# Hybrid layer on 8 cores: when the first eight weight units of the second ring may be fetched

## Chip, cores and metric

One Trainium2 chip, all 8 cores, one launch. Each core computes 64 of the 512 tokens (its own chunk) and recomputes what it needs of the 448 before. The metric is the device time in microseconds of the slowest core; the cores exchange nothing, so each runs for itself and shares only the memory behind it.

## The reference, cut to what matters

```
xn = rms_norm(h) ; p = xn @ W_in                       # one projection for the groups A, B, C
y_a = chunked attention (own chunk + 8 before, clipped relative bias)
y_b = RWKV-7 time mixing (token shift, decay, state update), 16 heads of 64 = 8 pairs
y_c = sliding-window attention with sinks
h += concat[y_a, y_b, y_c] @ W_out                     # 2048 x 2048
h += cross_attention(rms_norm(h), rms_norm(mem))       # 4 heads, 256 memory tokens
h += relu(rms_norm(h) @ W1)**2 @ W2                    # 2048 x 8192, 8192 x 2048
out = rms_norm(h)
```

All weights are float32 and pass through each core once.

## The kernel before

**Two kinds of weights.** The projections of K and V for all 512 tokens are computed with split operands: activations and weights are each divided into a high and a low part (`act_hi`, `act_lo`, 16 k-tiles of 512 tokens each; `w_hi`, `w_lo`), and three matmuls (L1213 to L1215, helper `split_mm`) replace one. Their weights come in 104 split units (`w_raw`, 256 KB each, `N_SPLIT` = 104): 24 for the first projections of group A, 16 for its V, and then 8 for each of the 8 pairs of heads of group B. Everything else (W_out, cross attention, W1, W2, the own chunk's projections) uses plain matmuls with a 64-token tile as the stationary operand and comes as 176 stream units of 1 MB each, numbered k = 0 to 175, in ring slots of 128 x 2048 floats.

**The rings.** `ring_slots` gives each stream unit its slot. Ring A has 4 slots and serves units 0 to 21. Units 22 to 29 (`K_B` = 22, `RING_B` = 8) are the first in the eight slots of ring B. Ring B lies over `act_hi` and `act_lo`: slot i of 0 to 3 over quarter i of `act_hi`, slot 4+i over quarter i of `act_lo`. So nothing may be loaded there until the last split matmuls have read the quarter. They are filled in the order slot 0, 4, 1, 5, 2, 6, 3, 7. Unit 30 begins ring C (slot `ring_c0`), units 31 and 32 reuse ring A, unit 33 reuses the slot of unit 22, and so on; from then on each unit waits for `unit_used` of the one that was in its slot. Units 39 to 43 open five more slots of ring C once the last pair's elementwise work is done.

**Stages.** Group B is worked off in stages of 24 positions (loop over `t` in each engine's program). Stage t does the split matmuls of pair t (8 split units, t < 8), the elementwise part and small matmuls of pair t-1 (`elem_stage`), and the state chain of pair t-2 (`chain_stage`). This text calls them stage 0 to 10 by t. Stage 7 has the last split matmuls. In its positions 14 to 23 stage t also has `level_t` (L1452) and `level_x` (L1460), each 64 matmuls of 32 x 32, and `corner_t`, `corner_x` (L1467, L1475), 32 each. Stage 8 has the same small matmuls for pair 7 and, in place of split matmuls, `output_first`: the products with W_out of stream units 20 to 27, unit 20+i at positions 3i and 3i+1 (helper `to_h`, L1586). Stage 9 uses units 28 to 31 and stage 10 units 32 to 35 for the memory keys and values (`mem_part`, L1608). Then come the rest of W_out, cross attention and, from unit 48 on, the MLP: 128 units, 4 matmuls of 128 x 512 each (L1750, L1586).

**Order of the transfers.** SyncE issues all split and stream units from one program, in a fixed order (`split_unit`, `stream_unit`). After the last split unit come units 22 to 175. SyncE stands still at each wait, so a wait holds back everything behind it. The wait in question is on `w_used`, which TensorE raises by one at the end of each split unit; units 97 to 104 are those of stage 7. At each start of a stage (position 0 of `elem_stage`) TensorE runs L1495 and L1496 once; these mark the stages in the trace. On core 1 stage 6 begins at 464.2 us, stage 7 at 513.5, stage 8 at 572.3, stage 9 at 622.1, and stage 10 ends at 695.3.

Of the kernel before, what the change touches and what calls it, by code (L numbers as in the profile page):

```python
# [42 lines left out]
UNITS = 8  # L43
# [9 lines left out]
N_SPLIT = N_PAIR + UNITS * PAIRS  # L53
# [6 lines left out]
RING_A, RING_B, RING_C = 4, 8, 7  # L60
# [30 lines left out]
def own_after(n):  # L91

    if n < N_AK1:
        return range(0, 3 if n == N_AK1 - 1 else 0)
    if n < N_AV:
        k = 3 + (n - N_AK1) // 2
        return range(k, k + (n - N_AK1) % 2)
    if n < N_AV + 12:
        return range(7 + n - N_AV, 8 + n - N_AV)
    return range(OWN_UNITS - 1, OWN_UNITS if n == N_PAIR - 1 else OWN_UNITS - 1)  # L100


def ring_slots():


    slot_a, slot_b, slot_c = 0, RING_A, RING_A + RING_B
    joins = {K_WO: [slot_a], K_WO + 1: [slot_a + 1], K_B: [slot_b + i for i in (0, 4, 1, 5, 2, 6, 3, 7)],
             K_C0: [slot_c], K_C: [slot_c + 1 + i for i in range(5)], K_C1: [slot_c + 6], K_A23: [slot_a + 2, slot_a + 3]}
    turn, slots, before, nth, last, count = [], [], [], [], {}, {}
    for k in range(K_ALL):  # L110
        if k < K_WO:
            s = slot_a + k % RING_A
        else:
            turn = joins.get(k, []) + turn
            s = turn.pop(0)
            turn.append(s)
        if k == K_WO:
            last = {}
        slots.append(s)
        before.append(last.get(s))  # L120
        last[s] = k
        count[s] = count.get(s, 0) + 1
        nth.append(count[s])
    return slots, before, nth


RING_SLOT, RING_BEFORE, RING_NTH = ring_slots()
# [15 lines left out]
def hybrid_layer(nc, x_turned, mem_turned, x_own, gains, w_split_in, w_lora, w_stream, pair_prm, lora_up, g_up, g_tail,  # L143
                 lora_mu, g_mu, a_bias_in, c_bias_in, sinks, norm_final, out):
    top = ExitStack()
    with top:
# [194 lines left out]
        def split_is_lora(n):  # L341
            return n < N_AK1 and n % 2 == 0

        def unit_width(n):
            return LORA_W if split_is_lora(n) else UNIT_W
# [17 lines left out]
        def ring(k):  # L363
            slot = RING_SLOT[k]
            if slot < RING_A:
                return ring_a[:, slot, :]
            if slot < RING_A + RING_B:
                return ring_b[:, slot - RING_A, :]
            i = slot - RING_A - RING_B
            if i == 0:  # L370
                return ring_c0[:, :]
            return ring_c[:, i - 1, :] if i < RING_C - 1 else ring_c1[:, :]
# [25 lines left out]
        @block.sync  # L398
        def _(sp):
            def split_unit(n):  # L400
                if n >= RAW:
                    sp.wait_ge(s["w_split"], n - RAW + 1)
                src = w_lora[n // 2] if split_is_lora(n) else w_split_in[n // 2 if n < N_AK1 else n - UNITS]
                sp.dma_start(w_raw[:, n % RAW, 0:unit_width(n)], src).then_inc(w_landed[n % RAW], 16)

            def stream_unit(k):
                before = RING_BEFORE[k]
                if before is not None:
                    sp.wait_ge(s["unit_used"], before + 1)
                    if before < OWN_FIRST:  # L410
                        sp.wait_ge(s["prev_done"], before + 1)
                elif k == K_WO:

                    sp.wait_ge(s["o_mm"], 2)
                elif k == K_WO + 1:

                    sp.wait_ge(s["mem_summed"], 1)
                elif K_B <= k < K_B + RING_B:

                    sp.wait_ge(s["w_used"], N_SPLIT - UNITS + 2 * ((RING_SLOT[k] - RING_A) % 4 + 1))  # L420
                elif k == K_C0:

                    sp.wait_ge(s["za_mm"], PAIRS)
                elif K_C <= k < K_C + 5:

                    sp.wait_ge(s["xT_ev"], PAIRS)
                    sp.wait_ge(s["y_mm"], PAIRS - 1)
                elif k == K_C1:

                    sp.wait_ge(s["y_mm"], PAIRS)  # L430
                elif k >= K_A23:

                    sp.wait_ge(s["unit_used"], K_MEMV + 4)
                sp.dma_start(ring(k), w_stream[k]).then_inc(landed[RING_SLOT[k]], 16)

            for u in range(UNITS):
                sp.dma_start(x_t[:, 2 * u:2 * u + 2, :].rearrange("p k n -> p (k n)"), x_turned[u]).then_inc(xt_in[u], 16)
                split_unit(2 * u)
                split_unit(2 * u + 1)
            for k in range(RING_A):  # L440
                stream_unit(k)
            for n in range(N_AK1, N_SPLIT):
                split_unit(n)
                for k in own_after(n - 6):
                    if n - 6 < N_PAIR and k + RING_A < OWN_UNITS:
                        stream_unit(k + RING_A)
                if n == N_PAIR + 20:
                    stream_unit(K_WO)
                if n == N_PAIR + 40:
                    stream_unit(K_WO + 1)  # L450
            for k in range(K_B, K_ALL):
                stream_unit(k)
            for b in range(2):
                sp.wait_ge(s["out_scaled"], b + 1)
                for half, hf in enumerate(HALF):
                    first = half * (D // 2) + b * 512
                    sp.dma_start(out[:, first:first + 512], h2[hf, b * 512:(b + 1) * 512]).then_inc(s["out_stored"], 16)
            sp.wait_ge(s["out_stored"], 64)
# [1417 lines left out]
```

## Time and profile before

| | us |
|---|---|
| median of three runs | 1111.28 |
| lowest, highest of them | 1107.28, 1176.19 |
| the profiled execution: its own time | 1111.94 |
| its span on the slowest core (core 1) | 1110.2 |
| spans of the eight cores | 1094.7 to 1110.2 |

The profile is one execution. Its time is counted from the first to the last instruction of each core (the span); the execution's own time is 1.7 us more. PE is the matmul engine (TensorE), PEld its weight loads, DVE is VectorE, ACT ScalarE, POOL GpSimd; SPq is SyncE, which issues transfers. "Issue" as a releaser means that an engine stood still and waited for nothing that the profile shows: no semaphore held it. The granted clock of TensorE is given as a share of 2.4 GHz.

### The profile page before, as it was taken

The page shows a single profiled execution, that of the slowest core. Times are in us where ns is not written, and L with a number is a line of the kernel's source. Part 1 is how long each engine was busy: PE and PEld are TensorE (multiplying, and loading weights), DVE is VectorE, ACT ScalarE, POOL GpSimd, SP SyncE. Part 2 cuts the span into 40 slices and gives each one's busy share as a digit, 9 for nine tenths or more (in the row PEclk, how much of TensorE's full clock was granted, in tenths as well). Part 3 has the DMA queues.
Part 4 walks back from the last instruction along what each step waited for, and adds up shares of the span by engine and source line. Part 5 has one row for each costly group of instructions (what it writes and reads, how often), then busy time and mean ns, then how long its engine had stood idle before and what let it go on. Part 6 is the DMA issues. An engine that isn't in the chain of part 4 may idle for free.

```text
span 1110.2 us, 23401 instructions; the slowest of 8 cores (1094.7 to 1110.2 us)
## 1 busy us (share of the span) xinstructions
PE 945.3 (85%) x10586; PEld 522.7 (47%) x10586; DVE 365.5 (33%) x725; ACT 205.6 (19%) x460; POOL 68.8 (6%) x117
## 2 busy tenths in 40 slices
PE   8979999979999999999988999989866666666764
PEld 6656566756767777776654444433211111111111
DVE  6566324576564656555434212110000000000001
ACT  6312112413241423324121210110000000000000
POOL 4620000054000000000000000000000000000000
PEclk9989999989999999999989799989999999999999
DMA  7958853242111211111547746899999999999996
GB/s 196 280 166 265 250 159 95 77 114 80 50 50 42 87 41 45 46 45 39 164 171 246 230 150 227 273 340 340 330 337 342 329 335 340 341 324 340 345 329 215
DMA packets 43747, 226.90 MB, mean 204 GB/s; under 512 B 5136, under 2 KB 6160, under 8 KB 20352
## 3 DMA queue, kind: packets, MB, share of 16 engines
q1 hardware_dynamic: 42368, 219.70, 60.7%
q0 software_dynamic: 1136, 5.68, 1.9%
q8 instruction: 83, 1.36, 0.5%
q14 instruction: 16, 0.13, 0.0%
q10 hardware_dynamic: 144, 0.03, 0.0%
HBM read 224.87 MB, written 0.52 MB: 203 GB/s over the span
## 4 chain that ended last, share of the span: by engine, by line
PE 60%; DMA 30%; DVE 5%; issue 2%; DVEq 1%; ACT 1%; SPq 0%; ACTq 0%
DMA ring_c<-in_w_stream 12%; PE ps L1213 10%; DMA ring_b<-in_w_stream 9%; PE ps L1219 9%; PE ps L1214 7%; PE ps L1215 7%; DMA ring_a<-in_w_stream 6%; PE ps L1608 6%; PE ps L1586 5%; PE ps L1750 3%; PE ps L1460 2%; PE ps L1452 2%; DMA w_raw<-in_w_split 2%; PE ps L1288 1%; DMA x_t<-in_x_turned 1%
## 5 line engine op out<-in xcount | busy, mean ns | idle before, releaser
L1213 PE MATMUL ps<-act_hi,w_hi 128*128 128x512 f32 x336 | 154.5, 460 | 12.5 <-DVE lora_pad L853 8.4
L1214 PE MATMUL ps<-act_lo,w_hi 128*128 128x512 f32 x336 | 134.4, 400 | 0.0
L1215 PE MATMUL ps<-act_hi,w_lo 128*128 128x512 f32 x336 | 134.2, 399 | 0.0
L805 DVE TENSOR_TENSOR w_lo<-w_raw,w_hi 128x512 fp32r<-128x512 f32 (+1 forms) x104 | 75.4, 730 | 118.9 <-ACT w_hi L594 118.9
L1198 DVE TENSOR_TENSOR relu_ff<-relu_ff 128x512 f32<-128x512 f32 x8 | 5.5, 692 | 306.1 <-ACT relu_ff L791 306.1
L594 ACT ACTIVATE w_hi<-w_raw 128x512 fp32r<-128x512 f32 (+1 forms) x104 | 63.1, 609 | 152.2 <-PE ps L1215 124.9
L1213 PEld LDWEIGHTS ps<-act_hi,w_hi 128*128 128x128 f32 x336 | 64.1, 191 | 42.5 <-issue 20.4
L1586 PE MATMUL ps<-ring_b,ff_turned 128*64 128x512 f32 x216 | 51.5, 602 | 26.2 <-DMA ring_b<-in_w_stream 25.5
L1215 PEld LDWEIGHTS ps<-act_hi,w_lo 128*128 128x128 f32 x336 | 64.5, 192 | 15.2 <-issue 0.2
L1750 PE MATMUL ps<-ring_b,h_turned 128*64 128x512 f32 x216 | 51.5, 602 | 22.8 <-DMA ring_b<-in_w_stream 22.3
L1214 PEld LDWEIGHTS ps<-act_lo,w_hi 128*128 128x128 f32 x336 | 64.8, 193 | 6.6
L1586 PE MATMUL ps<-ring_c,ff_turned 128*64 128x512 f32 x192 | 47.2, 613 | 24.1 <-DMA ring_c<-in_w_stream 22.1
L594 ACT ACTIVATE ff_turned<-ps 128x512 f32<-128x512 f32 x8 | 4.8, 597 | 313.7 <-PE ps L1223 313.7
L1750 PE MATMUL ps<-ring_c,h_turned 128*64 128x512 f32 x192 | 45.7, 609 | 12.7 <-DMA ring_c<-in_w_stream 12.7
L594 ACT ACTIVATE z_s<-ps 128x64 f32<-128x64 f32 x64 | 14.3, 223 | 176.4 <-PE ps L1219 176.3
L1586 PEld LDWEIGHTS ps<-ring_b,ff_turned 128*64 128x64 f32 x216 | 13.6, 136 | 62.5 <-DMA ring_b<-in_w_stream 42.1
L1750 PEld LDWEIGHTS ps<-ring_b,h_turned 128*64 128x64 f32 x216 | 13.8, 136 | 59.1 <-DMA ring_b<-in_w_stream 35.7
L1608 PE MATMUL ps<-ring_b,ring_a 128*128 128x512 f32 x80 | 39.7, 632 | 0.4 <-ACT invT L594 0.4
L1586 PEld LDWEIGHTS ps<-ring_c,ff_turned 128*64 128x64 f32 x192 | 11.7, 136 | 56.3 <-DMA ring_c<-in_w_stream 38.7
L1452 PE MATMUL ps<-inv,m_abT 32*32 32x32 f32 x2048 | 25.2, 197 | 15.2 <-DVE inv L1045 9.8
L1586 PE MATMUL ps<-ring_a,ff_turned 128*64 128x512 f32 x104 | 24.9, 603 | 13.6 <-DMA ring_a<-in_w_stream 12.9
L594 ACT ACTIVATE u_s<-ps,inv_ss 128x64 f32<-128x64 f32 x64 | 20.1, 314 | 83.6 <-PE ps L1219 83.6
(339 smaller groups left out, 1306.7 us busy)
## 6 DMA issues: line engine op xcount, KB each, us to landing
ring_b<-in_w_stream SPq DMA_DIRECT2D x72, 1024.0 KB, 33.1
ring_c<-in_w_stream SPq DMA_DIRECT2D x56, 1024.0 KB, 33.2
ring_a<-in_w_stream SPq DMA_DIRECT2D x52, 1024.0 KB, 14.1
w_raw<-in_w_split SPq DMA_DIRECT2D x96, 256.0 KB, 3.0
x_t<-in_x_turned SPq DMA_DIRECT2D x8, 512.0 KB, 6.7
ring_a<-in_mem_turned POOLq DMA_DIRECT2D x1, 2048.0 KB, 12.0
w_raw<-in_w_lora SPq DMA_DIRECT2D x8, 128.0 KB, 5.4
ring_a<-in_a_bias POOLq DMA_DIRECT2D x1, 1024.0 KB, 6.0
```

The source lines that it names most:

```text
L594: return nc.scalar.activation(dst, src, ACT.Copy, scale=scale)
L805: V.tensor_tensor(w_lo[:, n % SPL, 0:w], w_raw[:, n % RAW, 0:w], w_hi[:, n % SPL, 0:w].bitcast(F32), ALU.subtract).then_inc(s["w_split"], 1)
L1213: mm(dst, a_hi, b_hi, start=start, stop=False)
L1214: mm(dst, a_hi, b_lo, start=False, stop=False)
L1215: return mm(dst, a_lo, b_hi, start=False, stop=stop)
L1219: last = mm(dst[hf], lhsT[hf], rhs[hf], start=start, stop=stop)
L1288: last = mm(ps[hf, OWN_Q, :], xg[:, kt, L:], w[:, first:first + 512], start=kt == 0, stop=kt == KT - 1)
L1452: last = mm(ps[rows, b, packed(c)], m_abT[rows, block_cols(c, k)], inv[rows, packed(c)], start=True, stop=True)
L1460: last = mm(ps[rows, b, packed(c)], inv_b[rows, packed(c)], t_lev[rows, packed(c)], start=True, stop=True)
L1586: last = mm(ps[hf, banks[b], :], tile, w[:, first:first + 512], start=start, stop=stop)
L1608: last = mm(bank(banks[b]), mem_t[:, kt, b * P:(b + 1) * P], ring(k + j)[:, i * 512:(i + 1) * 512], start=kt == 0, stop=kt == KT - 1)
L1750: last = mm(ps[hf, c % 2, :], hT[:, kt % 8, kt // 8, :], w[:, first:first + 512], start=kt == 0, stop=kt == KT - 1)
```

## The change

The eight stream units that open ring B (k = 22 to 29) each wait for `w_used`. Before, the units of quarter i wait until 98, 100, 102 and 104 split units are used, for i = 0 to 3. Now all eight wait for 104, that is for the end of the last split unit of stage 7. No other instruction, order or wait differs; no instruction is added or taken away on any engine.

```
@@ stream_unit, on SyncE
                 elif K_B <= k < K_B + RING_B:

-                    sp.wait_ge(s["w_used"], N_SPLIT - UNITS + 2 * ((RING_SLOT[k] - RING_A) % 4 + 1))
+                    sp.wait_ge(s["w_used"], N_SPLIT)
                 elif k == K_C0:
```

## Rows read from the trace of the kernel before

**Rows 1.** The page, part 2: DMA traffic in 40 slices of 27.8 us.
```profile
GB/s 196 280 166 265 250 159 95 77 114 80 50 50 42 87 41 45 46 45 39 164 171 246 230 150 227 273 340 340 330 337 342 329 335 340 341 324 340 345 329 215
```
**Rows 2.** Span of the slowest core, mean granted clock.
```profile
core 1: 1110.2 us, clock 0.972
```
**Rows 3.** Stretches of core 1: stages 6, 7, 8, then 9 and 10, then the rest.
```profile
core 1: us, PE busy (x) PEld busy (x) DVE busy (x) ACT busy (x) POOL busy (x), PEclk, DMA share, GB/s
464.20:513.50 49.30, 48.94 (x1034) 35.11 (x1030) 28.18 (x65) 15.79 (x39) 0.00 (x0) 1.00 0.15 46
513.50:572.30 58.80, 52.68 (x1030) 37.56 (x1028) 26.79 (x63) 14.63 (x37) 0.00 (x0) 0.91 0.38 122
572.30:622.10 49.80, 42.64 (x1004) 24.14 (x1000) 23.58 (x58) 11.36 (x30) 0.73 (x1) 0.93 0.65 215
622.10:695.30 73.20, 73.10 (x298) 31.24 (x300) 13.03 (x23) 8.74 (x24) 1.67 (x3) 0.96 0.62 214
695.30:1101.00 405.70, 287.17 (x1266) 87.46 (x1266) 15.26 (x34) 17.94 (x37) 0.00 (x0) 0.98 0.98 331
```
**Rows 4.** Transfers issued by SyncE on core 1, timeline: start, length of the issues.
```profile
553.07 1.53 SPq L434 DMA_DIRECT2D ring_b<-in_w_stream  x2
...
572.14 0.80 SPq L434 DMA_DIRECT2D ring_b<-in_w_stream  x2
```
**Rows 5.** Waits of PE on core 1 in stage 6 (first row).
```profile
PE ps L1452 <- DVE inv L1045: 0.4, 1, 0.4
```
**Rows 6.** Waits of PE on core 1 in stage 7: total, times, longest.
```profile
PE ps L1452 <- issue: 3.6, 1, 3.6
PE ps L1460 <- issue: 2.1, 1, 2.1
```
**Rows 7.** Waits of PE on core 1 in stage 8.
```profile
PE ps L1460 <- issue: 3.2, 3, 1.6
PE ps L1452 <- issue: 1.6, 1, 1.6
```
**Rows 8.** Timeline of PE on core 1 around the longest stop in stage 7.
```profile
557.49 0.69 PE L1452 MATMUL ps<-inv,m_abT 32*32 32x32 f32 x56
561.76 0.33 PE L1452 MATMUL ps<-inv,m_abT 32*32 32x32 f32 x8 [3.59 <-issue]
```
**Rows 9.** The page, parts 1 and 3: PE's instructions and the packets of instruction queue 8.
```profile
PE 945.3 (85%) x10586; PEld 522.7 (47%) x10586; DVE 365.5 (33%) x725; ACT 205.6 (19%) x460; POOL 68.8 (6%) x117
...
q8 instruction: 83, 1.36, 0.5%
```
**Rows 10.** Stage 7 on core 3 and on core 6, columns as in rows 3.
```profile
514.90:572.40 57.50, 51.20 (x1031) 36.56 (x1029) 26.79 (x63) 14.65 (x37) 0.00 (x0) 0.94 0.34 125
```
```profile
509.60:563.80 54.20, 50.47 (x1032) 36.03 (x1028) 26.80 (x63) 14.63 (x37) 0.00 (x0) 0.97 0.39 133
```
**Rows 11.** Issues of ring_c at 622 to 625 us on core 1, and their landing.
```profile
L434 SPq DMA_DIRECT2D ring_c<-in_w_stream x5: 327/412/573, 622.1 to 624.1; - x5
...
DMA to landing us min/median/max: 7.5/13.5/18.3
```
**Rows 12.** Landing of the two ring_b units issued at 572 us on core 1.
```profile
DMA to landing us min/median/max: 6.7/8.1/9.4
```
**Rows 13.** Timeline of PE on core 1: first uses of units 22 and 23.
```profile
582.19 1.08 PE L1586 MATMUL ps<-ring_b,y_turned 128*64 128x512 f32 x4
...
586.46 1.08 PE L1586 MATMUL ps<-ring_b,y_turned 128*64 128x512 f32 x4
```
**Rows 14.** Issues of units 28 to 31 on core 1 (572 to 578 us): median us to landing.
```profile
ring_c<-in_w_stream SPq DMA_DIRECT2D x1, 1024.0 KB, 12.7
ring_a<-in_w_stream SPq DMA_DIRECT2D x1, 1024.0 KB, 13.2
```
**Rows 15.** Packets of instructions on core 1 from 594 to 620 us: packets, MB, share.
```profile
q8 instruction: 6, 0.10, 1.5%
```
**Rows 16.** DMA queues on core 1 in the one microsecond from 582 us: packets, MB, share.
```profile
q8 instruction: 1, 0.02, 5.7%
```

More of the change, by code:

```diff
@@ L418, in stream_unit @@
                 elif K_B <= k < K_B + RING_B:
-                    sp.wait_ge(s["w_used"], N_SPLIT - UNITS + 2 * ((RING_SLOT[k] - RING_A) % 4 + 1))
+                    sp.wait_ge(s["w_used"], N_SPLIT)
                 elif k == K_C0:
```

## The prediction

> **What bounds the kernel now.** I read the traffic over the whole span first, then the spans of the cores, then the busy times by stretch, then who waits for whom inside the three stages around the change. The traffic shows two regimes: far under its peak until the 20th slice, and about 330 to 345 GB/s in nearly every slice from the 27th on [rows 1]. The stretches say it more sharply [rows 3]. In stage 6 TensorE is busy for 48.94 of 49.30 us and the DMA engines for 15%. In stages 9 and 10 TensorE is busy for 73.10 of 73.20 us at a DMA share of 0.62. After that the DMA share is 0.98, and TensorE has work for only 287 of 406 us. So TensorE's program sets the pace up to about 695 us, and the rate of the weights sets it from there.
>
> The two halves are coupled at one point. The ring is full while TensorE is the slower one, so each further unit is issued when TensorE frees a slot. The long stretch of transfers therefore starts a given number of TensorE steps into the program, and its length is fixed by its bytes. What TensorE gains or loses before about 695 us passes on to the end one to one, as long as the transfers are not behind at that point.
>
> **The change, part by part.** It adds no instruction. It moves the issue of six transfers (units 22 to 27, two each at 98, 100 and 102 used split units) from stage 7 to its end; units 28 and 29 waited for 104 already. Three pairs of issues, of which the last stands in [rows 4] with the unchanged pair behind it, become one burst of eight at the end of stage 7.
>
> *Cost of SyncE's later wait.* Behind the waiting instruction on SyncE are unit 30 and all later ones. Before, unit 30 was issued after unit 29, at the end of stage 7, and it still is, some 2.5 us later: eight issues of 0.4 us each, a pair being 0.80 us long [rows 4], less the one pair that was there. All split units are issued ahead of this wait, so no split matmul waits for anything new.
>
> *Cost of the data arriving later.* Counted from the start of stage 8 (572.3 us), units 22 and 23 are first used at +9.9 and +14.2 us [rows 13]. Two units issued just before that point landed 6.7 and 9.4 us after their issue [rows 12]. Five units issued within 2.0 us landed 7.5 us after the first issue and 18.3 after the last [rows 11], hence (18.3 + 2.0 - 7.5) / 4 = 3.2 us for each further one, in order. So unit 22 lands at about +6.5, unit 23 at +9.7: margins of 3.4 and 4.5 us, growing, since a unit is used only every three positions. I cost this at nothing. The cover is gone if the first unit takes over 3.4 us longer than in [rows 12].
>
> *The backlog.* Six more units have to move after the start of stage 8: 6 x 3.2 = 19.2 us of transfer. Stage 8 leaves 0.35 x 49.8 = 17.4 us of the DMA engines free, and stages 9 and 10 leave 0.38 x 73.2 = 27.8 us [rows 3]. Together 45.2 against 19.2: the backlog is worked off before 695 us. Cost nothing at the end, but stage 8 will see the transfer engines busy nearly without a pause, where they were idle for a third of it.
>
> *What goes from stage 7.* Stages 6 and 7 have the same work: 1034 and 1030 matmuls, 1030 and 1028 weight loads [rows 3]. Stage 6 took 49.30 us at a granted clock of 1.00, stage 7 took 58.80 at 0.91. In stage 6 TensorE waited for nothing but 0.4 us of VectorE [rows 5]; in stage 7 it stood still for 3.6 + 2.1 = 5.7 us by "issue" [rows 6]. The longer stop begins at 557.49 + 0.69 = 558.2, in the middle of 64 equal small matmuls, of which 56 ran before it and 8 after [rows 8]. No semaphore stands between those. It begins 5 us after two stream units were issued at 553.07 [rows 4]. I read it as instructions that arrive late: PE and PEld have 2 x 10586 instructions, and queue 8 brought 83 packets [rows 9], hence one packet for every 255. The 32 x 32 matmuls eat up a packet quickest, and a packet that finds the transfer engines full of 1 MB units comes too late. The other 3.8 us of the 9.5 are matmuls that run slower: the granted clock drops from 1.00 to 0.91 in the stage that has the stops. I take the whole 9.5 us as gone on core 1. On cores 3 and 6 stage 7 took 57.50 and 54.20 us [rows 10], against a stage like the 49.3 of core 1 some 8.2 and 4.9 us too long. Core 1 is the slowest in the end, with 1110.2 us [rows 2], in part for this reason, so its gain counts nearly in full.
>
> This is where a page speaks against me. The Trainium skill's "Runtime: NRT & Kernel Launch", section "Instruction fetch mechanics", says that each engine fetches its program by its own DMA queue in blocks of 256 instructions while it executes the ones before, and that the cost is "mostly hidden". By that, nothing would be gained in stage 7 and the time would stay 1112. The block size agrees with the 255 above; "hidden" holds in stage 6 and, by the stops in [rows 6, 8], not in stage 7.
>
> *What comes in stage 8.* It has the same bursts of small matmuls, from its position 14 on, and already stops for 3.2 + 1.6 = 4.8 us [rows 7] at a DMA share of 0.65. Now the share will be close to 1 throughout. How long is a stop then? Not as long as the whole queue: an instruction packet moved in the microsecond from 582 us [rows 16], while unit 30, issued after 572.9, landed 12.7 us after its issue, so not before 585.6, and unit 31 later still [rows 14]. It overtook two units that were ahead of it. So a packet waits for what the engine has in hand, about one or two units of 3.2 us, as in the 3.6 us of [rows 6]. And a stop helps the packet after it, which travels while TensorE stands: of two packets in a row about one costs a stop. From position 14 to the end of stage 8 there are six packets, as in the stretch of [rows 15]: 8 x 64 small matmuls in L1452 and L1460 and 2 x 32 in the corners are 1152 instructions with their weight loads, 4.5 packets, and the rest is what lies between. By one stop to two packets that makes three. I take three of 3.6 us, the nearest row: 10.8 us, less the 4.8 that are there now = +6.0. The lower bound is 0 (the stops in stage 8 are no longer than now; 4.8 us is what three or four stops cost already). The upper bound is six stops of 3.6 us, 21.6 - 4.8 = +16.8. The clock in stage 8 is already at 0.93; I add nothing for it in the forecast and up to 2 us at the upper end.
>
> By the Trainium skill's "DMA: Bandwidth & Descriptors", section "Queues, rings and completion order", a DMA engine takes turns between its queues and changes over after some 9 to 17 descriptors. A unit has 128 rows of 8 KB over 16 engines, 8 to each, so a turn would be one to two units; an estimate from that and the 3.2 us is a wait of 3.2 to 6.4 us, and three stops in that size would be +4.8 to +14.4. The overtaking in [rows 16] agrees with it.
>
> **Sum**, against the profiled execution's own time: 1111.9 - 9.5 + 6.0 = 1108.4, so 1108. The median of the runs before, 1111.3, is 0.6 below the profiled one, so this is some 3 us under it, a difference well within 2% (22 us), which is about what a measurement of this kernel can tell from no change.
>
> **Rivals.**
> 1. *Stage 8 is spared.* The stops there stay at 4.8 us, because a packet waits for the unit in hand whether one or nine are queued. For it: stage 8 has a DMA share of 0.65 already, so most packets meet traffic now. Against it: its four stops are shorter than the 3.6 of stage 7, and the traffic in its second half has pauses. Time: 1111.9 - 9.5 = 1102.
> 2. *The packet waits for the whole queue* (the slower end). At about +21.6 us of stage 8, where the bursts begin, 13 units have been handed over, and (21.6 - 2) / 3.2 = 6 have landed; 7 x 3.2 = 22 us of queue lie before the packet, less some 2 us of instructions in hand. TensorE stops for 20 us, the queue drains meanwhile, and one more stop of 3.6 follows: 23.6 - 4.8 = +18.8, time 1111.9 - 9.5 + 18.8 = 1121. It decides from the point where stage 8 stops for more than 4.8 + 9.5 = 14.3 us in all. For it: stream units do land in order. Against it: the overtaking at 582 us [rows 16].
> 3. *The transfers are the bound from stage 8 on*, so the six units moved back lie on the path: -9.5 + 19.2 = +9.7, time 1122. For it: the end is bound by the rate. Against it: the 45 us of free DMA time counted above.
> 4. *Nothing on the path moves*: the excess of stage 7 isn't caused by its transfers, or another core sets the end; 1112. For it: the page on fetches, and the spread over cores (4.9 to 9.5 us in stage 7). Against it: stages 6 and 7 differ in nothing else.
>
> **How the numbers follow.** Forecast (gain in stage 7, about two thirds of it given back in stage 8) 0.57; rival 1 0.15; rival 2 0.08; rival 3 0.04; rival 4 0.12; something unseen over 2% 0.04. The forecast's own bounds are 1102 and 1121 by its ends of 0 and +18.8. The range takes in rival 1 and rival 4 and goes up to 1119, leaving out parts of rivals 2 and 3; below 1101 a gain would have to exceed all of stage 7's excess. Faster by over 2% would need 22 us, more than stage 7 and stage 8 have to give (9.5 + 4.8): 0.01. Slower by over 2% would need rival 2 with further stops, or something unseen: 0.04. Within 2%: 0.95.
>
> **What would show it.** Stage 7 of the changed kernel at 49 to 50 us on every core with no "issue" stop over 0.5 us; eight ring_b issues in one row just before stage 8; stage 8 at 53 to 59 us with 9 to 13 us of "issue" in three or four stops of 2.5 to 4.5 us; no wait of L1586 for ring_b there; stages 9 and 10 together at 73 us as before; 404 to 407 us from there to the end of the matmuls. A wait of L1586 for ring_b in stage 8 would refute the step on the data. Stage 8 under 51 us would be rival 1, over 62 us rival 2. A last stretch that is longer than 410 us would be rival 3, and a stage 7 still at 55 us or more rival 4.

## The result, and the profile after

The changed kernel is slower by a third of a per cent: 1113.06 us against 1108.70 us in the median of 20 runs each, ratio 1.0033, 95% interval [1.0021, 1.0045], or +3.7 us on 1110. I had forecast 1108, a gain of some 3 us. The time lies inside my range and well inside 2%, but on the other side. In some executions of either kernel the cores of one die show a lower clock and take longer; the ratio leaves these out, while the medians, 4.4 us apart, include them. The profiled execution of the changed kernel took 1111.41 us; its cores took 1099.2 to 1109.7 us and the slowest is again core 1. The profiled execution of the kernel before took 1111.94 us, 3.2 over the median of its 20 runs, so the two profiled executions by themselves show no difference; what follows compares their stages.

The stretches of core 1 follow, cut at the same places of the program and with the same columns as in [rows 3] (stage 7, stage 8, stages 9 and 10, the rest).

```profile
509.30:558.80 49.50, 48.92 (x1032) 35.05 (x1028) 26.81 (x63) 14.68 (x37) 0.00 (x0) 1.00 0.06 18
558.80:617.20 58.40, 46.50 (x1005) 25.72 (x1001) 23.57 (x58) 11.43 (x31) 0.73 (x1) 0.82 0.90 297
617.20:690.40 73.20, 73.13 (x298) 31.28 (x300) 13.05 (x24) 8.74 (x24) 1.67 (x3) 0.96 0.68 209
690.40:1100.40 410.00, 288.37 (x1266) 87.87 (x1264) 15.21 (x34) 17.98 (x37) 0.00 (x0) 0.98 0.97 328
```

Stage 7 fell from 58.80 to 49.50 us, the length of a stage without stream units. Stage 8 rose from 49.80 to 58.40 us. Look at PEclk beside it: 0.93 before, 0.82 now, at the same number of matmuls. Stages 9 and 10 didn't move. The last stretch took 410.0 us where it took 405.7.

SyncE's timeline on core 1 at the end of stage 7 has the eight units in one burst, as against the pairs of [rows 4]:

```profile
558.65 3.84 SPq L434 DMA_DIRECT2D ring_b<-in_w_stream  x8
```

The waits of PE in stage 8 on core 1 (total, times, longest) answer to [rows 7], 4.8 us by "issue" there:

```profile
PE ps L1460 <- issue: 7.5, 3, 3.8
PE ps L1452 <- issue: 2.0, 1, 2.0
```

In stage 7 of the changed kernel the only "issue" stop of core 1 is 0.2 us long. On none of the eight cores does a matmul wait for a transfer in stages 8 to 10.

One core is one draw. The next table has the mean over the eight cores of one profiled execution for the kernels of this study. Stages 7 and 8 are cut at the first L1495 of each. L1495 does not run in stage 9, which begins at its first L1608. "Stops" are the waits of PE by "issue" in stage 8; "rest" runs from the end of the last matmul of stage 10 to the last of the MLP. The ratio is to the kernel before in the same set of runs.

| kernel | stage 7 | stage 8 | stops | 9 and 10 | rest | ratio to before, 95% |
|---|---|---|---|---|---|---|
| before | 56.4 | 49.0 | 4.4 | 72.9 | 403.8 | 1 |
| changed | 49.5 | 58.1 | 9.1 | 72.9 | 405.3 | 1.0033 [1.0021, 1.0045] |
| e1 early0 | 49.5 | 54.0 | 7.4 | 72.7 | 404.3 | 0.9999 [0.9989, 1.0009] |
| e2 quiet | 49.6 | 43.4 | 1.1 | 71.9 | 406.0 | 0.9901 [0.9885, 0.9918] |
| e3 pieces4 | 49.5 | 58.9 | 10.0 | 73.1 | 404.6 | 1.0049 [1.0032, 1.0066] |
| e4 shift6 | 49.3 | 59.1 | 9.1 | 73.5 | 407.2 | 1.0050 [1.0033, 1.0067] |
| e5 before_hold | 56.0 | 44.2 | 1.2 | 72.3 | 407.3 | 0.9947 [0.9928, 0.9966] |
| e6 hold31 | 49.6 | 45.6 | 2.0 | 72.3 | 404.4 | 0.9910 [0.9883, 0.9937] |
| e7 pause3 | 49.7 | 58.0 | 11.1 by hand | 71.7 | 407.8 | one run |
| e9 oneflight | 49.6 | 50.4 | 5.3 | 72.0 | 415.2 | 1.0038 [1.0021, 1.0055] |
| e10 quiet again | 49.7 | 43.7 | 1.3 | 71.7 | 408.3 | 0.9902 [0.9877, 0.9927] |

In these means the change takes 6.9 us from stage 7, adds 9.1 to stage 8 and 1.5 to the rest: +3.7 us. That it equals the measured difference so closely is partly luck, as the rest varies by some us from profile to profile (406.0 and 408.3 in the two profiles of the same kernel, e2 and e10), and stage 7 itself began 0.7 us earlier in the changed kernel's profile.

**Do the instructions really come late?** The traces can be asked directly, as queue 8 is recorded too. Over the twelve traces of this study TensorE stops by "issue" 349 times in stages 7 and 8, and every one of these stops ends 1.1 to 1.6 us after a packet of queue 8 has finished. The first stop of the changed kernel's stage 8 on core 1 ends at 587.76 us; this packet moved between 585.0 and 586.6 us:

```profile
q8 instruction: 1, 0.02, 3.6%
```

The places are fixed as well. Counted in matmuls from the start of stage 8, the stops of the changed kernel stand before the 452nd, 580th, 707th, 835th and 963rd, on whichever core they occur, and nowhere else: 127 or 128 matmuls apart, so some 256 instructions with their weight loads. From such a place to the start of the next packet it took 4.3 us in the median (four places on eight cores), 2.5 in the kernel before, and 1.2 in the kernel of e2, whose transfers keep out of that part of the stage. So the packets are late, and they are late when transfers run.

### The profile page after: what moved, and what is told of

It is laid out like the page before. It is cut to its first block, busy times and chain, and to the rows that moved or that the text cites. A ratio compares the mean times of both kernels' runs of the same rounds, so it can differ in the third digit from the quotient of the medians.

```text
span 1109.7 us, 23401 instructions; the slowest of 8 cores (1099.2 to 1109.7 us)
## 1 busy us (share of the span) xinstructions
PE 944.9 (85%) x10586; PEld 523.7 (47%) x10586; DVE 362.4 (33%) x725; ACT 206.1 (19%) x460; POOL 69.3 (6%) x117
## 3 DMA queue, kind: packets, MB, share of 16 engines
q1 hardware_dynamic: 42368, 219.70, 60.7%
## 4 chain that ended last, share of the span: by engine, by line
PE 61%; DMA 30%; DVE 5%; issue 2%; ACT 1%; DVEq 1%; SPq 0%; ACTq 0%
DMA ring_c<-in_w_stream 12%; PE ps L1213 11%; DMA ring_b<-in_w_stream 10%; PE ps L1219 9%; PE ps L1214 8%; PE ps L1215 7%; DMA ring_a<-in_w_stream 6%; PE ps L1608 6%; PE ps L1586 5%; PE ps L1750 3%; PE ps L1452 2%; PE ps L1460 2%; DMA w_raw<-in_w_split 2%; PE ps L1288 1%; PE ps L1279 1%
## 5 line engine op out<-in xcount | busy, mean ns | idle before, releaser
L805 DVE TENSOR_TENSOR w_lo<-w_raw,w_hi 128x512 fp32r<-128x512 f32 (+1 forms) x104 | 72.8, 703 | 116.5 <-ACT w_hi L594 116.2
L1586 PE MATMUL ps<-ring_b,ff_turned 128*64 128x512 f32 x216 | 51.5, 602 | 23.5 <-DMA ring_b<-in_w_stream 22.8
L1750 PE MATMUL ps<-ring_b,h_turned 128*64 128x512 f32 x216 | 51.5, 602 | 22.8 <-DMA ring_b<-in_w_stream 22.4
L1586 PE MATMUL ps<-ring_c,ff_turned 128*64 128x512 f32 x192 | 46.5, 605 | 26.6 <-DMA ring_c<-in_w_stream 24.5
L1586 PEld LDWEIGHTS ps<-ring_b,ff_turned 128*64 128x64 f32 x216 | 13.6, 136 | 59.7 <-DMA ring_b<-in_w_stream 39.2
L1608 PE MATMUL ps<-ring_b,ring_a 128*128 128x512 f32 x80 | 39.7, 631 | 0.5 <-ACT invT L594 0.5
L1586 PEld LDWEIGHTS ps<-ring_c,ff_turned 128*64 128x64 f32 x192 | 11.7, 136 | 58.8 <-DMA ring_c<-in_w_stream 41.2
L1750 PE MATMUL ps<-ring_a,h_turned 128*64 128x512 f32 x104 | 26.8, 646 | 13.3 <-DMA ring_a<-in_w_stream 13.3
L1586 PE MATMUL ps<-ring_a,ff_turned 128*64 128x512 f32 x104 | 24.9, 603 | 12.9 <-DMA ring_a<-in_w_stream 11.5
```

The lines of the kernel that those rows point to most:

```text
L805: V.tensor_tensor(w_lo[:, n % SPL, 0:w], w_raw[:, n % RAW, 0:w], w_hi[:, n % SPL, 0:w].bitcast(F32), ALU.subtract).then_inc(s["w_split"], 1)
L1586: last = mm(ps[hf, banks[b], :], tile, w[:, first:first + 512], start=start, stop=stop)
L1608: last = mm(bank(banks[b]), mem_t[:, kt, b * P:(b + 1) * P], ring(k + j)[:, i * 512:(i + 1) * 512], start=kt == 0, stop=kt == KT - 1)
L1750: last = mm(ps[hf, c % 2, :], hT[:, kt % 8, kt // 8, :], w[:, first:first + 512], start=kt == 0, stop=kt == KT - 1)
```

## The experiments

**e1, the first quarter early.** Only units 22 and 23 keep their early wait.

```
-                    sp.wait_ge(s["w_used"], N_SPLIT)
+                    sp.wait_ge(s["w_used"], N_SPLIT - 6 if k < K_B + 2 else N_SPLIT)
```

> The changed kernel, but units 22 and 23 wait for 98 used split units again (before the positions with small matmuls of stage 7); the other six still for 104. Late instructions theory: stage 7 stays at 49 to 50 us with no issue stop over 0.5 us, since both units have landed before position 14. Stage 8 has 6.4 us of transfer less ahead of it, its bursts still meet full traffic for most of their length: stage 8 at 56 to 58 us instead of 58.4, issue stops 8 to 9 us. Time 1 to 2 us under the changed kernel, 1.002 of before. Rival (any stream transfer in stage 7 slows it, whatever runs then): stage 7 at 51 to 52 us, no net gain over the changed kernel.

Stage 7 stayed at 49.5 us with two units moving in it. So these two transfers, ahead of the small matmuls, cost nothing; the expensive ones were those that met the small matmuls. Stage 8 took 54.0 us, less than the 56 to 58 expected: the last stop, in L1452, is gone on seven of the eight cores, as I read it because two units less were left to move. The ratio is 0.9999, on the level of the kernel before and 3.8 us under the changed one, twice what I expected.

**e2, no transfer in the bursts of stage 8.** As e1, and unit 30 is held until the end of stage 8:

```
                 elif k == K_C0:
-                    sp.wait_ge(s["za_mm"], PAIRS)
+                    sp.wait_ge(s["xT_ev"], PAIRS)
```

> As e1, and unit 30 (with all behind it) waits until the last pair's small matmuls are evacuated, at the end of stage 8. So only six units move at the start of stage 8 (19 us) and its bursts from +21.6 us on meet no traffic. Late instructions theory: stage 7 at 49.5, stage 8 at 45 to 46 us with under 1 us of issue stops, so 12 to 13 us less than in the changed kernel; units 30 to 51 (22 x 3.2 = 70 us) then fit into the 73 us of stages 9 and 10, with at most 3 us lost at their end. Time 1111.9 - 12.5 + 2 = about 1101, ratio to before 0.990 to 0.995. Rival (the last stretch is bound by transfers that are given late, whatever TensorE does): the 30 us of transfer moved back come back at the end, time 1112 or more.

Stage 7 took 49.6 us on core 1. Its stage 8, and 9 with 10, columns as above:

```profile
561.40:604.10 42.70, 39.37 (x1005) 22.73 (x1001) 23.57 (x58) 11.43 (x31) 0.73 (x1) 1.00 0.46 151
604.10:674.80 70.70, 69.68 (x296) 30.21 (x296) 13.03 (x23) 8.70 (x24) 1.67 (x3) 1.00 0.98 330
```

Its only stop by "issue" in stage 8:

```profile
PE ps L1452 <- issue: 0.8, 1, 0.8
```

Stage 8 takes 43.4 us in the mean where no bulk transfer meets its small matmuls, 2 us less than I expected. The clock stays at 1.00 on seven cores. Core 7 took 46.1 us at 0.92, with one stop of 1.3 us. The transfers held back move in stages 9 and 10, where the DMA engines now work 98% of the time and TensorE isn't held up by it (69.68 of 70.70 us busy). I read that from the counts: 592 matmuls and weight loads in 70.7 us there, 2006 in the 42.7 us of stage 8, so a packet of instructions lasts far longer. This kernel is 1% faster than the kernel before: 1100.08 us in the median beside 1110.06 of before. Run once more as e10, it gave 0.9902.

> The quiet kernel of e2 once more beside it, to see whether its 0.990 holds in another set of runs: 0.988 to 0.992. One unit in flight lowers the stops but leaves them; no transfer in the bursts takes them away, so this is 6 to 9 us under e9.

**e5, the hold alone.** The same hold of unit 30, put into the kernel before, with its quarter waits in stage 7 untouched.

> The kernel before with one wait changed: unit 30 and all behind it wait for the end of the last pair's small matmuls (end of stage 8), as in the quiet kernel; the quarter waits of stage 7 stay as before. If the losses of stages 7 and 8 are separate and additive: stage 7 at 56 us (mean of the cores) as before, stage 8 at 43 to 44 us instead of 49, so 5 us under before: ratio 0.995. If the loss in stage 7 comes from somewhere else than transfers meeting the bursts there, stage 7 goes to 50 here too.

Stage 7 stays at 56.0 us and stage 8 falls to 44.2. The two losses are separate, and within the intervals additive: 0.9947 by the hold alone, 0.9901 with stage 7 mended too.

**e6, seven units instead of six.** Unit 30 goes at the start of stage 8 and the hold begins at unit 31.

```
                 before = RING_BEFORE[k]
+                if k == K_C0 + 1:
+                    sp.wait_ge(s["xT_ev"], PAIRS)
```

> The quiet kernel, but unit 30 goes at the start of stage 8 and the hold begins at unit 31. Seven units are then moved from the start of stage 8 (22.4 us, landed at +24.5) instead of six; the first burst begins at +21.6. Theory: the first packet of the bursts is late by 1 to 2 us in stage 8 (44 to 46 us instead of 43.4), against 3.2 us less to move in stages 9 and 10. Time within 0.2% of the quiet kernel, more likely slower. If the last stretch of the quiet kernel (406 us instead of 404) is longer because the ring was filled late, it is 2 us shorter here.

The first stop of the bursts, in L1460, is back on seven of the eight cores with 0.4 to 2.1 us and stage 8 is 2.2 us longer than in e2, as expected; the rest is 1.6 us shorter, which is less than the 2.3 us between e2 and e10. The two can't be told apart in time.

**e4, the same program with the blocks shifted.** Six more warming matmuls at the very start of TensorE's program, which the trace shows as 12 matmuls and 12 weight loads.

```
-            for i in range(12):
+            for i in range(18):
                 mm(ps[:, 7, 0:P], ones[:, :], ones[:, :], start=True, stop=True)
```

> The changed kernel with 6 more warming matmuls on TensorE at the very start (12 more matmul records, 12 more weight loads; they write a bank that is not read). It shifts what lies in each block of 256 instructions and nothing else of note. Late instructions theory: the stops stand at block ends, so each moves 12 matmuls earlier in the program: in stage 8 of core 1 the split of 47 and 17 of L1460 becomes 35 and 29, 27 and 37 becomes 15 and 49, 62 and 2 of L1452 becomes 50 and 14, and 10 and 54 moves out ahead of L1460. Rival (the stops come from the small matmuls' reads or from the landing data, at set moments): the stops stay where they are or scatter. Time within 0.3% of the changed kernel.

The changed kernel, timeline of PE on core 1 (start, length, count; the bracket is the idle time before):

```profile
584.02 0.60 PE L1460 MATMUL ps<-t_level,inv_turned 32*32 32x32 f32 x47
587.76 0.44 PE L1460 MATMUL ps<-t_level,inv_turned 32*32 32x32 f32 x17 [3.14 <-issue]
588.13 1.98 PE L1586 MATMUL ps<-ring_b,y_turned 128*64 128x512 f32 x4
...
596.13 1.08 PE L1586 MATMUL ps<-ring_b,y_turned 128*64 128x512 f32 x4
...
604.97 1.07 PE L1452 MATMUL ps<-inv,m_abT 32*32 32x32 f32 x62
608.03 0.22 PE L1452 MATMUL ps<-inv,m_abT 32*32 32x32 f32 x2 [1.99 <-issue]
```

e4, the same view:

```profile
588.24 0.50 PE L1460 MATMUL ps<-t_level,inv_turned 32*32 32x32 f32 x35
591.22 0.44 PE L1460 MATMUL ps<-t_level,inv_turned 32*32 32x32 f32 x29 [2.48 <-issue]
...
601.98 0.47 PE L1219 MATMUL ps<-z_s,invT 64*64 64x64 f32 x3
605.16 0.36 PE L1219 MATMUL ps<-z_s,invT 64*64 64x64 f32 x1 [2.70 <-issue]
...
608.98 0.95 PE L1452 MATMUL ps<-inv,m_abT 32*32 32x32 f32 x50
611.74 0.32 PE L1452 MATMUL ps<-inv,m_abT 32*32 32x32 f32 x14 [1.81 <-issue]
```

47 and 17 became 35 and 29; 62 and 2 became 50 and 14; the stop that stood after 10 matmuls of L1460 stands ahead of the last of four in L1219, 11 matmuls earlier. So it is on every core: the five places of stage 8 moved by 12, 12, 11, 12 and 12 matmuls. The one of 11 I leave unexplained. A stop is tied to a place in the instruction stream, not to an operation or a time. The block of 256 instructions of the Trainium skill's "Runtime: NRT & Kernel Launch", section "Instruction fetch mechanics", agrees with this; its "mostly hidden" holds here only where no bulk transfer runs beside a burst of short instructions. In time it is 0.2% over the changed kernel by the ratios (1.0050 against 1.0033, intervals that overlap), inside the 0.3% I expected; stage 7 began 3.4 us later in the profile, ahead of all that is studied here.

**e3, shorter DMAs.** Units 22 to 38 as four DMAs each.

```
-                sp.dma_start(ring(k), w_stream[k]).then_inc(landed[RING_SLOT[k]], 16)
+                n = PIECES[k]                                   # 4 for k = 22 to 38, else 1
+                for i in range(n):
+                    cols = slice(i * (SLOT // n), (i + 1) * (SLOT // n))
+                    sp.dma_start(ring(k)[:, cols], w_stream[k][:, cols]).then_inc(landed[RING_SLOT[k]], 16)
...
-                pe.wait_ge(landed[RING_SLOT[k]], 16 * RING_NTH[k])
+                pe.wait_ge(landed[RING_SLOT[k]], 16 * RING_LANDED[k])
```

> The changed kernel, but each of the units 22 to 38 is issued as four DMAs of 128 rows x 2 KB instead of one of 128 rows x 8 KB. Same bytes at the same time. If an instruction packet waits for the DMA that each engine has in hand (turn by turn), the turn is a quarter as long or holds more DMAs: issue stops in stage 8 fall from 9.5 us to 3 to 5, stage 8 at 50 to 53 us. If it waits by bytes or by the load on the engines as such, the stops stay at 9 to 10 us and stage 8 at 58. If shorter descriptors slow the stream, L1586 waits for ring_b in stage 8.

Nothing was gained: 10.0 us of stops in the mean, stage 8 at 58.9, and 4.3 us again from a place of the stops to the next packet. My reading that a packet waits for one or two DMAs in hand falls in this form. The wait isn't set by a number of queue entries either, as these became shorter too: the transfer queue moved its 219.70 MB in 49712 packets against 42368. In the terms of the Trainium skill's "DMA: Bandwidth & Descriptors", section "Queues, rings and completion order", an engine changes between its queues after some 9 to 17 descriptors. If the packets of the trace are these descriptors, a wait of one such turn would have become shorter here, and it didn't. Whether bytes, time or the load as such sets it, these runs don't show.

**e8 and e9, one unit in flight.** SyncE waits for the landing of unit k-1 before it issues unit k, for k = 23 to 38.

```
+                if K_B < k < K_C:
+                    sp.wait_ge(landed[RING_SLOT[k - 1]], 16 * RING_NTH[k - 1])
                 sp.dma_start(ring(k), w_stream[k]).then_inc(landed[RING_SLOT[k]], 16)
```

> The changed kernel, but SyncE issues each of the units 23 to 38 only when the one before it has landed, so at most one unit is in flight in stage 8 (one per 4.8 us or so, some 220 GB/s). If an instruction packet waits behind what is in flight on each DMA engine, the wait is at most one unit: stops of 0.5 to 2 us, 3 to 6 us in all, stage 8 at 48 to 52 us, time 4 to 7 us under the changed kernel. If it waits the same 5 us as long as any large transfer runs, the stops stay at 9 us and stage 8 at 58. Units 24 and 25 land at +15 and +20 us, their first uses stand at +20 and +26, so no wait of L1586 for ring_b over 1 us.

The interval of e8 was too wide to tell (ratio 1.0018, [0.9979, 1.0057]), so the same kernel was run again:

> The kernel of e8 once more, since its timing there was too disturbed to tell. By the profile of e8 (stage 8 at 51 us in the mean over the cores, stops 5 us) and the mean of 58 us in the changed kernel, 6 to 7 us under the changed kernel, so a ratio to before of 0.996 to 0.999. If what stage 8 gains is lost later by a slower stream, 1.003 again.

The stops fell to 5.3 us and stage 8 to 50.4, in the upper part of what I expected. So a packet comes sooner with one unit in flight: 2.6 us from a place of the stops to the next packet, against 4.3. Whether that comes from the shorter queue isn't separated, as the DMA engines were also less busy (0.57 of stage 8 in the mean, 0.90 in the changed kernel; the kernel before, with its deeper queue at 0.67, had stops of 4.4 us). But the time was 1.0038, not 0.996 to 0.999; this is the other case that the expectation names. Core 2 of e9, stage 8, stages 9 and 10, the rest:

```profile
562.10:611.40 49.30, 41.05 (x1004) 23.38 (x1001) 23.57 (x58) 11.41 (x31) 0.73 (x1) 0.97 0.54 194
611.40:682.10 70.70, 69.68 (x295) 30.23 (x296) 13.03 (x23) 8.71 (x24) 1.68 (x3) 1.00 0.73 242
682.10:1105.00 422.90, 292.89 (x1268) 88.53 (x1266) 15.25 (x34) 17.95 (x37) 0.00 (x0) 0.98 0.98 332
```

TensorE reached the end of stage 10 at 682.1, but the rest took 422.9 us. The issue of a unit at 682 to 684 us shows why:

```profile
DMA to landing us min/median/max: 22.8/22.8/22.8
```

In the kernel before, on core 1, the same unit (52, the first of the long stretch) was issued at 695.3 and landed 6.9 us later. With one unit in flight the stream falls behind through stage 9, and the debt of 16 us (22.8 - 6.9) is paid at the end. In the mean over the cores unit 52 landed 16.5 us after its issue against 5.9 in the kernel before, a debt of 10.6, and the rest took 11.4 us longer. This is my rival 3, made real by another edit: it takes a delay that stages 9 and 10 can't absorb.

**e7, stops without late instructions.** The quiet kernel, with TensorE held three times in stage 8 while GpSimd runs memsets of a dead buffer.

```
+            for i in range(3):                                  # GpSimd
+                pool.wait_ge(s["x_mm"], X_PER_PAIR * (PAIRS - 1) + i + 1)
+                for _ in range(8):
+                    step(nc.gpsimd.memset(gup_t[:, 0:512], 0.0))
+                pool.sem_inc(s["made"], 1)
...
+                    if q == PAIRS - 1 and 1 <= lv <= 3:         # TensorE, before level_t
+                        pe.wait_ge(s["made"], 3 + lv)
```

> The quiet kernel with three stops of TensorE put into stage 8 by hand: GpSimd runs eight 128x512 memsets after each of the first three small-matmul levels of the last pair, and TensorE waits for them before the next level. No instruction packet is late. If what a stop costs beyond its own length comes from the clock that is granted after it, then stage 8 grows by the stops (about 3 x 3 us) and by 0.5 to 1 us more for each us of stop, with the granted clock of the stage down from 0.93 or more to about 0.82, as in the changed kernel. Rival (the slower matmuls of the changed kernel come from the traffic itself): stage 8 grows by the stops alone and its clock stays.

Core 1, stage 8, and its three stops there:

```profile
560.20:619.80 59.60, 46.45 (x1005) 26.03 (x1001) 23.68 (x58) 11.42 (x31) 13.31 (x25) 0.83 0.32 108
```
```profile
PE ps L1458 <- POOLq L584: 10.9, 3, 4.4
```

Against e2 the stops grew from 1.1 to 11.1 us in the mean and stage 8 from 43.4 to 58.0: 10.0 us of stops cost 14.6 us. The clock fell to 0.83 at a DMA share of 0.32. So matmuls as slow as those of the changed kernel need no traffic: stops alone bring them. Not all is settled by this. Against e2 the changed kernel lost the same 14.7 us of stage 8 with only 8.0 us of added stops; what makes its stops dearer isn't shown. And not every stop has this price. On core 3 of the kernel before stage 8 had 5.1 us of stops, one of them 3.0 us long, and the clock stayed at 1.00:

```profile
572.40:619.90 47.50, 39.86 (x1004) 23.01 (x1001) 23.57 (x58) 11.42 (x31) 0.73 (x1) 1.00 0.65 226
```

## Why the prediction went wrong

The mechanism held: late instruction packets, a gain in stage 7, a loss in stage 8, nothing lost to the data. Two terms of the sum were too favourable, and the forecast of a gain turned into a loss. In means over the cores I forecast -9.5 + 6.0 = -3.5 us and the profiles show -6.9 + 9.1 + 1.5 = +3.7. Of the 7.2 us between, 3.1 are the cost in stage 8, 2.6 the gain in stage 7 and 1.5 the last stretch; none of the three turns the sign alone.

*What bounds the kernel, and the coupling.* Right: TensorE's stages up to about 695 us, transfers after. e2 passes 11 of the 13.4 us that its stages gained on to the end; e9 shows the case where it doesn't.

*The cost of SyncE's later wait, of the late data, of the backlog.* Right at zero. No wait for a transfer in stages 8 to 10, and stages 9 and 10 at 72.9 us in the mean before and after. Unit 52, issued as stage 10 ends, landed 6.0 us later in the mean over the cores, against 5.9 before: the backlog was gone by then.

*The cost in stage 8.* This step failed: I put its added stops at three of 3.6 us, +6.0 net, and the slower clock after them at nothing. Core 1 has 9.5 us in four, three of them of 2 to 4 us, so the stops grew by 4.7 us, less than my +6.0. But stage 8 grew by 8.6 us on core 1 and 9.1 in the mean, because after the stops the matmuls run slower: four matmuls of L1586 took 1.98 us at 588 us, right after a stop, and 1.08 at 596 (the timeline under e4). My text has "I add nothing for it in the forecast". Yet the row for stage 7 had it: 9.5 us lost at 5.7 us of stops. With the same 1.7 on the 4.7 us of added stops the cost is 8 us. That the sum came within 5 us of the measured time is partly luck: stops put too long stood against no slower clock, and the sum started from a profiled execution 3.2 us over the median of its kernel.

*The gain in stage 7.* The mechanism was right, and e1 and e4 show it. The size was right for core 1 (9.3 us against 9.5) and wrong as a gain of the kernel. I took it from the core that came out slowest in one execution, which was slowest in part because its stage 7 was the longest of the eight (58.8 us against 54.2 to 57.5). In the mean the gain is 6.9 us. I had the rows of cores 3 and 6 with 8.2 and 4.9 and still counted the largest "nearly in full". With 6.9 and 8 us the sum is +1, not -3.5.

*The last stretch.* I assumed it unchanged at 404 to 407 us. It took 399.6 to 410.5 on the eight cores, 405.3 in the mean (+1.5). Where two neighbouring cores (0 and 1, 2 and 3, and so on) end stage 10 within 2 us of each other, it took 408.6 us in the mean of 5 pairs; where they are 3 us or more apart, 403.8 in 14 pairs (profiles of before, changed, e1, e3 and e4, which hold nothing back). In the profile of the kernel before neighbours are 4 to 9 us apart; the changed kernel has cores 0 and 1 within 0.1 us, and they took 408.5 and 410.5, which also passes the 410 us that I had set as the sign of rival 3. Rival 3 it is not, as no backlog was left (above). This is an association over profiles; no experiment set the distance, so the cause stays open.

*The rivals.* Rival 1 (stage 8 spared) is refuted by 9.1 us more in stage 8, rival 4 by the 6.9 us less in stage 7. Rival 2 (the whole queue) fell short: stops of 9.1 us, not 24. Its price stands as +18.8 in the forecast's own bounds, where the stage's upper bound was worked out as +16.8; the result is inside both. What sets the length of a packet's wait isn't settled: not the whole queue, not one DMA (e3), and less with one unit in flight (e9).

## What to carry to other kernels

A step with many short instructions on an engine needs its instruction packets on time, so keep bulk transfers out of it, even if they have to wait for a stretch with long instructions; moving them from one such burst to the next gained nothing here. Price a stop of TensorE with the slower clock after it, here in the mean 1.5 (e7) to 1.9 (the changed kernel against the one before) times its length. Size a gain by the mean over the cores, not by the slowest core of one execution, whose bad luck is part of why it is the slowest.

## What the runs showed of the hardware

- TensorE's program comes in packets, one for every 255 instructions (83 of queue 8). With transfers in flight one comes late by some us, and TensorE stops in the middle of equal matmuls, at the same few places on every core and run, 127 or 128 matmuls apart; 12 more matmuls ahead move a place by 12 (one of five by 11).
- Each of 349 such stops ends 1.1 to 1.6 us after a packet of queue 8 has finished.
- After stops the granted clock of the stage is lower, whatever their cause: 0.82 on core 1 with late instructions at a DMA share of 0.90, 0.83 with hand-made stops at 0.32, 1.00 in the quiet kernel with one stop of 0.8 us. It doesn't follow every stop: 1.00 on core 3 of the kernel before, at 5.1 us of stops.
- Four times as many DMAs of a quarter the size gave the instruction packets no earlier turn (10.0 us of stops against 9.1).
